# Three of eight expert rows on VectorE, instead of one, in half-heads 2 to 15 of a PEER layer

**Trace summary.** One profiled execution on the slowest core, in us unless ns is written; L12 is line 12 of the kernel. 1 busy time (PEld: TensorE's weight loads), 2 busy tenths in 40 slices (PEclk: granted clock), 3 DMA queues, 4 the chain that ended last, 5 costly groups with the idle time before them and its releaser, 6 DMA issues.

```text
span 3149.2 us, 32098 instructions
## 1 busy us (share of the span) xinstructions
PE 2848.7 (90%) x8858; PEld 1633.7 (52%) x8858; DVE 2346.6 (75%) x5052; ACT 789.4 (25%) x1478; POOL 1810.0 (57%) x1595
## 2 busy tenths in 40 slices
PE   8999799897998889969499986677999999999997
PEld 7887644343443334324244432255666666666664
DVE  5656688867688787878778989888577766677766
ACT  4775121211333223321121211266200000010000
POOL 0000357777777777777777777745545444455542
PEclk9999899998999999989799998889999999999999
DMA  4223689999999999999999999988999999999996
GB/s 178 97 98 138 222 311 373 402 389 365 401 372 373 375 359 396 408 372 380 326 384 369 365 328 344 344 323 330 384 402 402 380 392 397 399 390 376 396 398 246
DMA packets 319569, 1077.34 MB, mean 342 GB/s; under 512 B 32304, under 2 KB 65072, under 8 KB 318384
## 3 DMA queue, kind: packets, MB, share of 16 engines
q0 software_dynamic: 221184, 805.40, 67.1%
q1 hardware_dynamic: 96928, 265.36, 22.4%
q10 hardware_dynamic: 1296, 4.72, 0.4%
HBM read 1052.29 MB, written 23.07 MB: 341 GB/s over the span
## 4 chain that ended last, share of the span: by engine, by line
PE 64%; DVE 18%; issue 5%; DMA 5%; POOL 3%; ACT 3%; DVEq 2%; ACTq 0%; POOLq 0%; SPq 0%
PE ps L1123 14%; PE ps L1157 14%; PE ps L1166 13%; PE ps L907 8%; PE ps L916 7%; DVE u_area L1603 6%; DMA v_rows<-peer_v_dram,id_now 2%; POOL v_rows L558 2%; PE ps L1022 2%; DVE acc L1628 2%; DMA u_area<-peer_u_dram,id_now 2%; PE ps L1146 2%; PE ps L931 1%; POOL u_area L548 1%; PE ps L993 1%
## 5 line engine op out<-in xcount | busy, mean ns | idle before, releaser
L558 POOL DMA_INDIRECT v_rows<-peer_v_dram,id_now x768 | 939.6, 1223 | 566.4 <-DVE acc L1628 281.3
L1123 PE MATMUL ps<-v_rows,diag 128*128 128x512 f32 x1912 | 887.8, 621 | 203.0 <-ACT diag L750 120.0
L548 POOL DMA_INDIRECT u_area<-peer_u_dram,id_now x768 | 841.7, 1096 | 347.9 <-issue 207.0
L1123 PEld LDWEIGHTS ps<-v_rows,diag 128*128 128x128 f32 x1912 | 375.1, 200 | 684.2 <-issue 558.7
L1603 DVE CUSTOM_DVE_ANT_0 u_area<-u_area,x_now 128x1024 f32<-128x1024 f32 x504 | 594.2, 1224 | 88.4 <-DMA u_area<-peer_u_dram,id_now 81.7
L1157 PE MATMUL ps<-v_area,du 128*128 128x256 f32 x2048 | 462.6, 379 | 0.0
L1157 PEld LDWEIGHTS ps<-v_area,du 128*128 128x128 f32 x2048 | 389.1, 190 | 106.6 <-issue 60.3
L1628 DVE SCALAR_TENSOR_TENSOR acc<-v_rows,wact,acc 128x1024 f32<-128x1024 f32 x286 | 367.5, 1285 | 36.1 <-DMA v_rows<-peer_v_dram,id_now 9.0
L1603 DVE CUSTOM_DVE_ANT_0 u_area<-u_area,x_area 128x1024 f32<-128x1024 f32 x264 | 317.9, 1221 | 12.8 <-DMA u_area<-peer_u_dram,id_now 7.2
L740 ACT ACTIVATE hact<-hdot 128x8 f32<-128x8 f32 x96 | 20.0, 209 | 1087.4 <-DVE hdot L1603 1087.3
L907 PE MATMUL ps<-x_area,w_area 128*128 128x512 f32 x640 | 279.9, 592 | 0.0
(11 more groups left out here) (228 smaller groups left out, 2978.0 us busy)
## 6 DMA issues: line engine op xcount, KB each, us to landing
du<-u_t_dram SPq DMA_DIRECT2D x128, 512.0 KB, 11.1
dv<-peer_v_dram SPq DMA_DIRECT2D x128, 512.0 KB, 12.1
w_area<-w_mix_dram SPq DMA_DIRECT2D x64, 512.0 KB, 6.6
w_area<-w_q_dram SPq DMA_DIRECT2D x32, 576.0 KB, 6.9
gate_scratch<-stage SPq DMA_DIRECT2D x8, 2048.0 KB, 8.9
u_area<-peer_u_dram,id_now POOLq DMA_INDIRECT x768, 8.0
v_rows<-peer_v_dram,id_now POOLq DMA_INDIRECT x768, 7.9
w_area<-w_gb_dram SPq DMA_DIRECT2D x16, 640.0 KB, 5.4
```

The lines of the kernel that those rows point to most:

```text
L548: eng.indirect_dma_start(u_ring[s], None, peer_u, bass.IndirectOffsetOnAxis(ap=id_now[:, H // 2 % 2, k:k + 1], axis=0)).then_inc(u_in[s], 16)
L558: eng.indirect_dma_start(v_ring[s], None, peer_v, bass.IndirectOffsetOnAxis(ap=id_now[:, H // 2 % 2, k:k + 1], axis=0)).then_inc(v_in[s], 16)
L1123: mm = eng.matmul(ps[:, j, :], diag[:, s, :], v_ring[s][:, j * HALF:(j + 1) * HALF], start=False, stop=False, skip_group_check=True)
```

**Old kernel.**

| what | value |
|---|---|
| median of three runs | 3150.33 us |
| the profiled execution | 3150.93 us |
| its span | 3149.2 us |
| TensorE matmul busy | 2848.7 us (90%) |
| VectorE busy | 2346.6 us (75%) |
| GpSimd busy | 1810.0 us (57%) |
| ScalarE busy | 789.4 us (25%) |
| data moved by DMA | 1077.34 MB, mean 342 GB/s |
| mean granted TensorE clock | 0.956 of full speed |

**Task.**

```python
def reference(x, ...):                      # x: (1, 1024, 1024)
    proj = x @ w_in                         # 1024 -> 6144
    xa, ga, u, v, g = split(proj)
    ya = gelu(ga) * rg_lru(causal_depthwise_conv(xa, ...), ...)
    yb = chunked_spatial_gating(u, v, ...)  # gelu, LN, masked 128x128 position mixing
    y = sigmoid(gate_a) * ya + sigmoid(gate_b) * yb
    x = layer_norm(ALPHA * x + y @ w_out, ln1_g, ln1_b)
    x = layer_norm(ALPHA * x + peer(x, ...), ln2_g, ln2_b)
    return x

def peer(x, wq, sub_keys, u_tab, v_tab):
    q = (x @ wq).reshape(t, 8, 2, 128)
    scores = einsum('thpd,hpnd->thpn', q, sub_keys)
    s1, i1 = top_k(scores[:, :, 0], 16)
    s2, i2 = top_k(scores[:, :, 1], 16)
    cand_s = s1[..., :, None] + s2[..., None, :]
    cand_i = i1[..., :, None] * 128 + i2[..., None, :]
    top_s, pos = top_k(cand_s.reshape(t, 8, 256), 16)
    idx = take_along_axis(cand_i.reshape(t, 8, 256), pos)
    gate = softmax(top_s)
    h = einsum('thkd,td->thk', u_tab[idx], x)
    return einsum('thk,thkd->td', gelu(h) * gate, v_tab[idx])
```

**Modification.**

`by_vector` now returns 3 for half-heads 2 to 15, where it returned 1. Half-heads 0 and 1 (and the first two of every block) stay wholly on TensorE, and 16 to 47 keep their three rows on VectorE. All counts of semaphores come from `by_vector` and follow.

```diff
 def by_vector(H):
     if H >= 72:
         return RING
     if H % 16 < 2 or H >= 48:
         return 0
-    return 1 if H < 16 else 3
+    return 3
```

**After the run.** Change in run time: +0.51%.

With three rows on VectorE in half-heads 2 to 15 the kernel took 3165.76 us (median of five runs, 3162.74 to 3170.65) against 3150.33 us; the ratio is 1.0051, 95% interval 1.0040 to 1.0062. That is 16 us more (0.0051 x 3150), where 5 us less were forecast. The profiled execution has a span of 3164.0 us, 14.8 us above that of before.

A forecast was written before the change was run, and what follows sets the result against it. Taken as bound: TensorE from 650 to 750 us, until the transfers bind; VectorE in the crowded half-heads. -8 + 2 + 2 gave about -4 us, with 1 us more gain for a fuller queue: 3145 us, range 3128 to 3160.

The forecast's parts named there:

- The sizes of what moves: Half-heads 2 to 15, 28 rows: TensorE loses 1.72 us a row, 48 us in all; VectorE gets 36 us.
- A gain of 8 us where TensorE is busy 50 of 50 us: 650 to 750 us: 3.4 us a half-head off TensorE's path until transfers bound; 1.3 us gained in each of about six.
- 2 us lost in the crowded half-heads: 500 to 550 us, key selection: VectorE has 2.2 us free a half-head, needs 2.6; 0.3 us lost in some six.
- 2 us lost around the layer norm behind 750 us: From 750 us VectorE is on the chain too; some of the rows' 2.6 us a half-head adds time, 2 us allowed.
- 1 us gained by a fuller queue: GpSimd's value gathers waited 26.1 us for TensorE to free slots; 1 us of gain added for that.
- The way to the other side: Crowded half-heads: late slots delay gathers, VectorE's 2.6 us show in six, 15 us against 8; slower by over 0.2%: 0.24.

**Why the prediction was wrong.**

The main cause of the 16 us: the change gave VectorE 28 more adds of 1.285 us in half-heads 2 to 15, 36 us, and its waits took in only a part of them; the rest came on top of the time. Two idle adds of the same size a half-head, put into the kernel before with nothing else changed, made it slower by a ratio of 1.0063 (1.0050 to 1.0076), as much as the change itself (1.0051, 1.0040 to 1.0062); and the changed kernel with the two added adds cut to 8 of 1024 columns was back at a ratio of 1.0000 (0.9992 to 1.0009).

Point by point:

- **The sizes of what moves.** It was said that TensorE loses 1.72 us a row, 48 us in all, and VectorE gains 1.287 us a row, 36 us. VectorE's side held: its adds measured 1.285 us each, and its busy time rose by 35 us. TensorE's busy time fell by 32 us and not by 48, though all 112 matmuls of the 28 rows are gone: its granted clock from 450 to 800 us fell from 0.96 to 0.88, and the row matmuls that stayed took longer (632 ns on average, where it was 621).
- **A gain of 8 us where TensorE is busy 50 of 50 us (650 to 750 us).** This is the step that failed: it took TensorE for the bound there and VectorE's adds for free. The change done from half-head 10 on alone, which covers that stretch, gave a ratio of 1.0010 (1.0001 to 1.0018), 3 us lost. Faster transfers, from which the 8 us were to come, need GpSimd to start its gathers earlier, and GpSimd did not wait for TensorE. Its waits for other engines in the kernel before, from 640 to 800 us:

```profile
POOL v_rows L558 <- DVE acc L1628: 6.6, 1, 6.6
...
POOL v_rows L558 <- PE ps L1123: 0.9, 3, 0.3
POOL u_area L548 <- PE ps L1123: 0.6, 2, 0.3
```

That is 1.5 us for TensorE, and 6.6 us for an add of VectorE. The full windows look like TensorE working off a backlog: it was busy 37.70 of 50 us just ahead of them (600 to 650 us) and 32.55 of 50 us just behind (750 to 800 us), with a single wait of 17.5 us. They also hold only four half-heads (from 10 to 16 one takes 24.6 us on average), where the sum counted six. In the changed kernel with the added adds cut short, the relieved TensorE waited for value rows instead, 44.3 us in place of 5.6 us between 450 and 800 us, and the transfers moved 376 GB/s as against 379. No run shows a gain from the relief; none excludes a few us either, as that kernel still had 28 adds of 8 columns on top of the old work of VectorE, 8.9 us with their gaps.
- **2 us lost in the crowded half-heads.** The mechanism was right and the size was off. The change in half-heads 2 to 9 alone cost a ratio of 1.0027, 8.5 us. VectorE's free time had been taken as 50 us less its busy time, 2.2 us a half-head, all of it open to the adds. From 450 to 640 us of the kernel before it was not busy for 190 - 164.4 = 25.6 us, but its waits for rows (8.8 us) and scores (6.4 us) make only 15.2 us of that. The other 10.4 us, most of it between one instruction and the next, the adds did not use: in the changed kernel VectorE was not busy for 12.9 us of that stretch, of which 2.5 us were these two waits (1.8 us for rows, 0.7 us in front of the max of the scores), and 10.4 us were left as before. So the waits took in some 13 us; sixteen adds with their gaps are 22.0 us, which leaves 9 us.
- **2 us lost around the layer norm behind 750 us, and 1 us gained by a fuller queue.** Neither was tested by itself. All of the change from half-head 10 on costs 3 us, which leaves room for the first. The second rested on 26.1 us that GpSimd's value gathers waited for TensorE from 410 to 810 us; 19.8 us of that lay ahead of 450 us, before the first of the moved rows is added, and from 450 to 800 us such waits only fell from 6.0 to 3.7 us.
- **The way to the other side.** The prediction named slower by late slots and VectorE's time together, about 3158 us. The time came out beyond that. One half of its mechanism fell: with the slots still released behind the key selection and only VectorE's time cut away nothing was lost, and in the changed kernel GpSimd never waited from 450 to 640 us for a slot that VectorE frees. The other half, VectorE's time, is the cause, and it cost time behind the crowded half-heads too.

TensorE's clock is not the cause either. Its mean grant fell from 0.956 to 0.948, but the changed kernel with the added adds cut short had 0.949 and lost nothing, and the kernel before with two idle adds was slow at 0.956.

What stays open: what TensorE's relief is worth by itself, as every run that has it also changes VectorE's work; whether the two halves of the change lose more together than apart; and how much of the loss passes through GpSimd. It was nearly as full as VectorE (149.2 us busy and 33.6 us between two issues, of 190 us from 450 us on), and the issue of a value gather there took 1.40 us on average in the changed kernel, and as much in the kernel before with two idle max instructions a half-head added, but 1.25 us in the kernel before itself. Against this as the limit speaks that VectorE waited for rows for only 1.8 us there, where it had been 8.8 us.

**What to carry to other kernels.**

Before work is moved from one engine to another in a pipeline with rings, ask of each whether it sets the pace over the whole stretch; a full 100 us between two windows that are not full can be a backlog and no bound, and the waits of the engine that starts the transfers help to tell which. Count the receiving engine's free time by its waits and not by 100% less its busy share, and ask what the relieved engine will wait for next. The cheap test is to put the receiver's added work in by itself, idle, and to take it out by itself; count in what a shortened instruction still costs.

**What the runs showed of the hardware.**

GpSimd's issue of a gather mostly takes 0.94 us, but 1.99 us beside VectorE's dot products when these run back to back. GpSimd, changed kernel (start us, us):

```profile
502.75 1.99 POOL L558 DMA_INDIRECT v_rows<-peer_v_dram,id_now  x1 [0.30 <-issue]
505.04 1.99 POOL L558 DMA_INDIRECT v_rows<-peer_v_dram,id_now  x1 [0.30 <-issue]
507.33 0.93 POOL L558 DMA_INDIRECT v_rows<-peer_v_dram,id_now  x1 [0.30 <-issue]
...
519.33 1.60 POOL L548 DMA_INDIRECT u_area<-peer_u_dram,id_now  x1 [0.30 <-issue]
521.24 1.08 POOL L558 DMA_INDIRECT v_rows<-peer_v_dram,id_now  x1 [0.30 <-issue]
522.62 1.07 POOL L558 DMA_INDIRECT v_rows<-peer_v_dram,id_now  x1 [0.30 <-issue]
```

VectorE, changed kernel:

```profile
503.85 1.22 DVE L1603 CUSTOM_DVE_ANT_0 u_area<-u_area,x_now 128x1024 f32<-128x1024 f32 x1
505.00 1.22 DVE L1603 CUSTOM_DVE_ANT_0 u_area<-u_area,x_now 128x1024 f32<-128x1024 f32 x1
506.14 1.22 DVE L1603 CUSTOM_DVE_ANT_0 u_area<-u_area,x_now 128x1024 f32<-128x1024 f32 x1
...
518.84 4.04 DVE L1628 SCALAR_TENSOR_TENSOR acc<-v_rows,wact,acc 128x1024 f32<-128x1024 f32 x3
```

The two run in step: a dot product starts every 1.15 us and a gather every 2.29 us, that is one gather for two dots. Beside the adds, which start every 1.37 us, the first gather took 1.60 us and the next two start 1.38 us apart, one for one. Behind 507 us, where the dots are over, a gather takes 0.93 us again; and in the kernel with the idle max, a gather beside the max took 0.94 us:

```profile
539.40 0.94 POOL L548 DMA_INDIRECT u_area<-peer_u_dram,id_now  x1 [0.31 <-issue]
```

```profile
538.37 2.53 DVE L1768 MAX8 hot<-acc 128x8 f32<-128x1024 f32 x2
```

The Trainium skill, page "SBUF — State Buffer", section "SBUF: two separate sides", says that VectorE and GpSimd share a pair of ports that is locked for a whole instruction, and that a VectorE operation with two SBUF inputs takes it against a GpSimd operation that reads SBUF. The trace agrees, with 1.99 us beside the dots (two SBUF inputs) and 0.94 us beside the max (one). The adds have two as well, and beside them a gather took 1.08 us; they leave 0.09 us between one and the next, and the dots leave nothing, but no run tests that this is the reason. The lock does not explain the loss: adds and max of the same length cost the same, ratios of 1.0063 and 1.0058.
